# A hybrid DeltaNet and latent-attention layer on one core: latents and queries prepared inside the input projection, query tiles taken from the last prompt tile to the first

## The chip, the core and the metric

The kernel runs on one core of a Trainium2 chip. A core has a matrix engine (TensorE, PE in the rows, with its weight loads as PEld), a vector engine (VectorE, DVE), an activation engine (ScalarE, ACT), a general engine (GpSimd, POOL) and SyncE (SP), which issues most of the DMA transfers. Each engine runs its own instructions in order and waits on semaphores for the others. SBUF and PSUM are the on-chip memories; PSUM has eight banks of 512 fp32 columns in 128 partitions, called `PS` here. The metric is the device time of one execution in microseconds (us), as a median of several runs. The chip grants TensorE one of two clocks, 2.4 GHz or 1.2 GHz; the profile shows the granted clock of a stretch as a share of 2.4 GHz.

## The reference, cut to what matters

One layer for 1024 prompt tokens and 32 sample tokens with 256 cached ones. All is fp32; products that need full precision are done as three products of split operands (a high and a low part).

```python
h = rms(x) * (1 + scale) + shift                       # 1056 tokens x 1024
qkv, z_a, beta, alpha, q_raw, ckv_raw, kr_raw, z_b, g_a, g_b = split(h @ w_in)
# branch a: short convolution of qkv, gated DeltaNet over chunks, rms, silu(z_a)
# branch b: latent attention, 8 heads, q = 128 plain + 64 rotated columns per head
q_nope = rms(q[..., :128]);   q_rope = rope(rms(q[..., 128:]))
ckv = rms(ckv_raw);           kr = rope(rms(kr_raw))    # both are outputs too
k_nope = rms(ckv_all @ w_uk); v = ckv_all @ w_uv        # ckv_all, kr_all: with the cache
s = (q_nope @ k_nope + q_rope @ kr_all) * 192**-0.5     # masked by chunks of 64
o_b = softmax(s) @ v
y = x + gate * ((sigmoid(g_a)*(u_a @ w_o_dn) + sigmoid(g_b)*(u_b @ w_o_mla)) @ w_out)
```

## The kernel before

The program is written engine by engine, and a counting meeting of all five engines (`meet`, L353) parts it into passes: the projection, the latents, the attention, the DeltaNet recurrence, and the output with its branches.

**Projection** (L1898 to L1974 on TensorE). The input matrix is cut into 73 column chunks, listed in `ORDER`, two to a unit of weights. Chunk p is eight k steps of nine matmuls of 352 columns (L1964) into banks 0 to 5, three banks for even p and three for odd p. SyncE loads the weights of a unit, ScalarE makes the high part (L1769), VectorE the low part (L2061), ScalarE takes the finished chunk out of PSUM (L1789, or L1781 to L1783 for the 24 convolved chunks, whose taps VectorE applies at L2071 to L2074), and SyncE stores it to `scratch_proj`. Banks 6 and 7 serve **side jobs**: small work for the recurrence that TensorE does between the matmuls of the chunks. The dictionary `side` gives each job its slot; there are two slots per chunk, after k = 3 and after the last k. `pe_side` begins with `pe.wait_ge(s_sr, turns[job])`: a side job starts only when the job before it has been read out of banks 6 and 7, since all use the same two. The jobs are `kt` and `qt` (transposes of a tile of keys or queries of the DeltaNet), `kk` and `qk` (its products, L2002), `vt` (values) and `f1` to `f3` (joining the inverse blocks, L2010 to L2016). `S0` = 46 is the half chunk at which the first tile begins. Next to them VectorE inverts all the 64 x 64 blocks by `eliminate` (L2123 and L2126) in the 11 chunks from `W_INV` = 43, then the sample's blocks (`sample_inverse`, from L2130), then some scalars (`dve_q_scalars`), all without a break; `inverse_in` on SyncE loads what `f1` needs once that has signalled, and `F0` = 112 places the first `f1`.

**Latents** (L372 to L610). For each of 11 tiles of 128 keys: transpose the raw latent to tokens (L416), square and sum (L493), normalise and rotate (`dve_latent`, L547 to L565), store it as an output, transpose it back (L421), split it, multiply by both matrices (`pe_up`, 24 matmuls of 512 columns each, L433), and normalise (L576 to L582) and transpose back the keys (L440). Both products of keys and transposed keys use banks 4 and 5, so the product of tile t waits for the keys of tile t - 1 to be taken out. The matrices are loaded in eight slices through two buffers, each split in two steps (L520, L606).

**Attention** (L614 to L905). Nine query tiles (eight of the prompt from the first to the last, then the sample), each with 8 heads; tile i of the prompt sees 128 (i + 1) keys. A head is scores, a maximum (L871), the exponential (L784), transposes (L727), a copy (L800, L898) and the product with the values (L739). The queries of the next tile are prepared between the heads: 28 transposes (L700) through bank 7, squares (L771), sums and inverse roots (L830 to L842), the rotation on GpSimd (L813 to L823). `turn` orders these jobs, each of which waits for the read of the one before.

**Recurrence** (L1227 to L1420). Nine tiles, each with six arrays of 512 KB loaded into one of four buffers (`DQ`), and a gate tile `ZA` loaded on the same queue.

Of the kernel before, what the change touches and what calls it, by code (L numbers as in the profile page):

```python
# [34 lines left out]
NT = SEQ // P  # L35
TOK = SEQ + DEC
# [23 lines left out]
ORDER = list(range(8, 16)) + list(range(0, 8)) + [C_MISC] + list(range(16, C_MISC))  # L60
UNITS = [ORDER[n:n + 2] for n in range(0, 16, 2)] + [[C_MISC]] + [ORDER[n:n + 2] for n in range(17, NCHUNK, 2)]
# [37 lines left out]
def build(nc, a, o, scr, ctx):  # L99
# [76 lines left out]
    Pm = euf[HB:P, 512:1024].rearrange("p (h n) -> p h n", h=H)  # L176
    p1.close()
# [27 lines left out]
    s_av = sem("decay_vectors_loaded")  # L205
# [27 lines left out]
    s_edT = sem("edges_transposed")  # L233
    s_edc = sem("edge_rows_ready")
# [27 lines left out]
    NKT = NT + PAST // P + 1  # L262
# [3 lines left out]
    rotk = sb(p2, "rotk", [P, NT + 1, 2, ROPE])  # L266
# [4 lines left out]
    rotq = sb(p2, "rotq", [P, NT + 1, 2, ROPE])  # L271
# [5 lines left out]
    lat = sb(p2a, "lat", [P, KV])  # L277
    kr2 = sb(p2a, "kr2", [P, 2, ROPE])

    kvg = sb(p2a, "kvg", [P, KV])  # L280
    latT = sb(p2a, "latT", [P, KR + 1, P])
    gq = sb(p2a, "gq", [P, 2, ROPE])
    lst = sb(p2a, "lst", [P, 3, H + 2])
    lrt = sb(p2a, "lrt", [P, 2, ROPE])
    kn = sb(p2a, "kn", [P, H * HD])
    rot = kn[:, 0:(NT + 1) * ROPE].rearrange("p (t n) -> p t n", n=ROPE)
    Uraw = sb(p2a, "Uraw", [P, 2, KR, 256])
    ksq = Uraw[:, 0].rearrange("p a b -> p (a b)")
# [7 lines left out]
    qtok = sb(p2b, "qtok", [P, H, QH])  # L296
    qsq = sb(p2b, "qsq", [P, H, QH])
    qrr = sb(p2b, "qrr", [P, H, ROPE])
    qrs = sb(p2b, "qrs", [P, H, 2, ROPE], F32R)
    qrx = sb(p2b, "qrx", [P, 2, H, ROPE])  # L300
    on = sb(p2b, "on", [P, 4, P])
    ub = sb(p2b, "ub", [P, 2, 4, P])
    sb(p2b, "attention_spacer", [P, 2048])
    qraw = sb(p2b, "qraw", [P, 12, P])
    qst = sb(p2b, "qst", [P, 3, 2, H])
    amx = sb(p2b, "amx", [P, 2, 2])
    ars = sb(p2b, "ars", [P, 2, 4])
    ari = sb(p2b, "ari", [P, 4])
    p2b.close()
# [3 lines left out]
    s_tab = sem("mla_vectors_loaded")  # L313
    s_rot = sem("rotary_tables_ready")
# [5 lines left out]
    s_la = sem("latent_token_major")  # L320
# [3 lines left out]
    s_lb = sem("latent_transposed")  # L324
    s_lh = sem("latent_hi_ready")
    s_krT = sem("rotary_key_ready")
# [12 lines left out]
    s_qe = sem("q_ready")  # L339
# [19 lines left out]
    def sp_latents(sp):  # L359
        sp_lraw(sp, 0, 0)  # L360
        for i in range(2, 8):
            if i == 2:
                sp.wait_ge(s_la, 1)
                sp_lraw(sp, 1, 1)
                sp_lout(sp, 0, P, o["new_ckv_prompt"][0, 0, 0:P], o["new_krope_prompt"][0, 0, 0:P])
            if i == 4:
                sp.wait_ge(s_la, 2)
                sp_lraw(sp, 2, 2)
                sp_lout(sp, 1, P, o["new_ckv_prompt"][0, 0, P:2 * P], o["new_krope_prompt"][0, 0, P:2 * P])
            sp.wait_ge(s_ul, i - 1)  # L370
            sp_w_u(sp, i)
        with sp.Fori(2, NT) as t:  # L372
            sp.wait_ge(s_la, t + 1)
            sp_lraw(sp, t + 1, t + 1)
            sp_lout(sp, t, P, o["new_ckv_prompt"][0, 0, bass.ds(t * P, P)], o["new_krope_prompt"][0, 0, bass.ds(t * P, P)])
        for i in range(PAST // P):

            sp.wait_ge(s_lb, NT + i)
            sp.wait_ge(s_lout, 32 * NT)
            sp.dma_start(lat[:, :], a["cache_ckv"][0, 0, i * P:(i + 1) * P]).then_inc(s_lca, 16)  # L380
            for d in range(2):
                sp.dma_start(kr2[:, d], a["cache_krope"][0, 0, i * P:(i + 1) * P]).then_inc(s_lca, 16)
# [10 lines left out]
    def sp_latents_early(sp):  # L393
# [5 lines left out]
        for i in range(2):  # L399
            sp_w_u(sp, i)  # L400
# [23 lines left out]
    def pe_up(pe, slot, j, bank, done, first=False, read=None):  # L424

        for half in range(2):
            if first:
                pe.wait_ge(s_ul, 4 * (1 - j) + 2 * half + 2)
# [1835 lines left out]
```

## Time and profile before

| | us |
|---|---|
| median of 3 runs | 2021.6 |
| lowest and highest run | 2019.99, 2028.02 |
| the profiled execution, whole | 2023.3 |
| its span in the trace | 2021.5 |
| TensorE busy in the span | 1825.8 (90%) |
| VectorE busy | 919.0 (45%) |
| ScalarE busy | 623.9 (31%) |
| GpSimd busy | 241.8 (12%) |

The profile is of one execution. A busy TensorE is not one at its peak, since matmuls are pipelined. The span and the time of the whole execution differ by 1.8 us. The mean granted clock over the span was 0.949.

### The profile page before, as it was taken

To read this page: it belongs to the slowest core of one execution; us is meant where nothing else is said; L and a number is where in the kernel's file an instruction comes from. 1 tells how busy PE (TensorE), PEld (TensorE's weight loads), DVE (VectorE), ACT (ScalarE), POOL (GpSimd) and SP (SyncE) were. 2 spreads that over 40 slices of the span, in tenths; PEclk is the share of its full clock that TensorE was granted. 3 is DMA by queue.
4 is the path that set the end of the run, shared out by engine and by line. 5 is a ranking of instruction groups with operands and counts; after the bars stand their busy time and mean duration, and the time that the engine had idled before them with its cause. 6 is when DMAs were issued, how large, how long until landed. Compare 5 with 4: busy or idle time off the path is not lost. (4 is left out here: it accounts for less than half of the span.)

```text
span 2021.5 us, 28732 instructions
## 1 busy us (share of the span) xinstructions
PE 1825.8 (90%) x11162; PEld 1671.7 (83%) x11162; DVE 919.0 (45%) x1850; ACT 623.9 (31%) x1177; POOL 241.8 (12%) x193
## 2 busy tenths in 40 slices
PE   6899999999999999999976986589999776999898
PEld 2699999999999899999975774467877675999887
DVE  0554444645442798300005643456564346342333
ACT  2322224544432421222103332344433234120110
POOL 0111111334443000000000000333111000000000
PEclk9899999999999999999987998699999787999899
DMA  9222223577886733444223101122110994533321
GB/s 324 82 89 101 95 85 100 167 198 229 223 224 176 222 114 130 124 136 122 89 88 104 42 26 34 46 63 74 38 48 27 343 340 147 182 116 104 103 85 68
DMA packets 225310, 258.01 MB, mean 128 GB/s; under 512 B 41745, under 2 KB 192318, under 8 KB 225052
## 3 DMA queue, kind: packets, MB, share of 16 engines
q1 hardware_dynamic: 223756, 251.80, 39.8%
q10 hardware_dynamic: 1264, 4.39, 0.6%
q8 instruction: 86, 1.41, 0.3%
q14 instruction: 44, 0.36, 0.1%
q0 software_dynamic: 160, 0.05, 0.0%
HBM read 164.33 MB, written 91.88 MB: 127 GB/s over the span
## 5 line engine op out<-in xcount | busy, mean ns | idle before, releaser
L1964 PE MATMUL PS<-HH,WL 128*128 128x352 f32 (+1 forms) x1752 | 387.3, 329 | 4.9 <-DVE mod L2089 4.9
L1964 PE MATMUL PS<-HH,WH 128*128 128x352 f32 (+1 forms) x1752 | 379.3, 324 | 0.0
L1964 PE MATMUL PS<-HL,WH 128*128 128x352 f32 (+1 forms) x1752 | 378.8, 324 | 0.0
L1964 PEld LDWEIGHTS PS<-HH,WL 128*128 128x128 f32 (+1 forms) x1752 | 296.6, 190 | 7.2 <-issue 5.0
L1964 PEld LDWEIGHTS PS<-HH,WH 128*128 128x128 f32 (+1 forms) x1752 | 301.5, 188 | 0.3
L1964 PEld LDWEIGHTS PS<-HL,WH 128*128 128x128 f32 (+1 forms) x1752 | 298.8, 188 | 0.2
L2061 DVE TENSOR_TENSOR WL<-Wraw,WH 128x2048 fp32r<-128x2048 f32 (+1 forms) x37 | 92.9, 2512 | 190.7 <-ACT WH L1769 190.3
L1789 ACT ACTIVATE R<-PS 128x1056 f32<-128x1056 f32 (+1 forms) x49 | 51.5, 1051 | 265.7 <-PE PS L1964 265.6
L813 POOL TENSOR_TENSOR qrr<-qtok,qst 128x512 f32<-128x512 f32 x9 | 10.4, 1157 | 812.5 <-DVEq L840 812.5
L2074 DVE SCALAR_TENSOR_TENSOR R<-R,colA 128x1059 f32<-128x1059 f32 x72 | 97.2, 1349 | 5.8 <-issue 0.4
L739 PE MATMUL PS<-V,pT 128*128 128x128 f32 (+1 forms) x624 | 87.1, 283 | 12.9 <-ACT pT L800 12.7
L739 PEld LDWEIGHTS PS<-V,pT 128*128 128x128 f32 (+1 forms) x624 | 78.1, 194 | 19.3 <-ACT pT L800 17.2
L784 ACT ACTIVATE pr<-PS,amx 128x128 f32<-128x128 f32 (+8 forms) x72 | 51.4, 714 | 135.9 <-DVE amx L873 135.8
L1127 PE MATMUL PS<-FH,VL 128*128 128x352 f32 x384 | 84.1, 327 | 4.2 <-DVE FL L1106 4.2
L433 PE MATMUL PS<-UH,LL 128*128 128x512 f32 x176 | 72.9, 414 | 16.4 <-DVE UL L606 11.3
L714 PE MATMUL PS<-kT,qT 128*128 128x512 f32 (+4 forms) x208 | 85.3, 493 | 1.0 <-DVEq L854 1.0
L1127 PE MATMUL PS<-FL,VH 128*128 128x352 f32 x384 | 83.5, 326 | 0.0
L1127 PE MATMUL PS<-FH,VH 128*128 128x352 f32 x384 | 83.4, 325 | 0.0
L2071 DVE TENSOR_SCALAR R<-R,colA 128x1059 f32<-128x1059 f32 x24 | 19.9, 830 | 138.8 <-ACT R L1783 138.8
L433 PE MATMUL PS<-UL,LH 128*128 128x512 f32 x176 | 71.0, 403 | 0.0
L433 PE MATMUL PS<-UH,LH 128*128 128x512 f32 x176 | 70.5, 401 | 0.0
L1127 PEld LDWEIGHTS PS<-FH,VL 128*128 128x128 f32 x384 | 66.1, 191 | 5.0 <-issue 5.0
(303 smaller groups left out, 2922.1 us busy)
## 6 DMA issues: line engine op xcount, KB each, us to landing
scratch_proj<-R SPq DMA_DIRECT2D x72, 576.0 KB, 3.3
Wraw<-in_w_in SPq DMA_DIRECT2D x36, 1024.0 KB, 6.8
Wraw<-in_w_ada SPq DMA_DIRECT2D x12, 1024.0 KB, 6.6
job<-scratch_proj SPq DMA_DIRECT2D x18, 512.0 KB, 6.5
fr<-scratch_u SPq DMA_DIRECT2D x16, 528.0 KB, 5.1
gr<-scratch_proj SPq DMA_DIRECT2D x16, 528.0 KB, 3.6
qraw<-scratch_proj SPq DMA_DIRECT2D x9, 768.0 KB, 5.6
R<-scratch_gcum SPq DMA_DIRECT2D x9, 512.0 KB, 5.2
```

The costliest lines, as they stand in the source:

```text
L433: last = pe.matmul(PS[:, bank + half], l[:, slot, r], u[:, j, r, 512 * half:512 * half + 512], start=(r == 0 and begin), stop=(r == KR - 1 ...
L714: pe.matmul(out, qT[:, i % 2, h], kT[:, h, c:c + w], start=True, stop=False)
L739: last = pe.matmul(PS[:, 6, (h % 4) * P:(h % 4 + 1) * P], pT[0:w, x % 2, k], V[0:w, base // P + k, h * HD:(h + 1) * HD], start=(k == 0), s ...
L784: act.activation(pr[:, x % 2, 0:n], scores_of(x), ACT.Exp, bias=amx[:, x % 2, 1:2], scale=SCALE, accum_out=ars[:, x // 4 % 2, x % 4:x % 4 ...
L813: pool.tensor_tensor(qrr[:, :, :], qtok[:, :, HD:QH], r, ALU.mult)
L1127: last = pe.matmul(PS[:, 3 * (n % 2) + b, 0:TB], w[:, l % 2, k, (n % 2) * P:(n % 2) * P + P], u[:, k, b * TB:(b + 1) * TB], start=(k == 0 ...
L1789: act.activation(stage[0:m, p % 2, 0:TOK].rearrange("p (b n) -> p b n", b=3), PS[0:m, b0:b0 + 3, 0:TB], f).then_inc(s_stage, 1)
L1964: last = pe.matmul(PS[0:m, 3 * (p % 2) + b, 0:TB], w[:, u % 2, k, j * P:j * P + m], x[:, k, b * TB:(b + 1) * TB], start=(k == 0 and first) ...
L2061: dve.tensor_tensor(WL[:, u % 2, :, 0:n], Wraw[:, u % 2, :, 0:n], WH[:, u % 2, :, 0:n].bitcast(F32), ALU.subtract).then_inc(s_wlo, 1)
L2071: dve.tensor_scalar(cv, x[:, 0:XW - 3], taps[0], None, ALU.mult)
L2074: last = dve.scalar_tensor_tensor(cv, x[:, i:i + XW - 3], taps[i], cv, ALU.mult, ALU.add)
```

## The change

- **Side slots.** There are four slots per chunk instead of two, after k = 1, 3, 5 and 7. The jobs of before keep the old places (the odd slots, `at`), new jobs stand in even ones.
- **Latents in the projection.** Job `lt` transposes a latent tile to tokens, ScalarE squares it, VectorE normalises and rotates it (`latent`), and only at the end of that is the job counted as read. Job `lb`, four slots later, transposes it back; the result goes to DRAM (`scratch_latT`, `scratch_krT`). A tile begins every 6 slots from slot 124.
- **Queries in the projection.** Jobs `qa`, `qb`, `qc`, `qd` per tile, one tile every 10 slots from slot 192; sums on VectorE (`q_norms`), rotation on GpSimd (`rope`), results to DRAM (`scratch_qT`, `scratch_qrT`).
- **Room for it.** The chunk of the decay scalars moves from place 16 to 8, the latent and query chunks come before the gates, the DeltaNet tiles start at half chunk 40 instead of 46, the inverse is spread over 19 chunks from 40 on, and `F0` is 120.
- **The latent pass** reads the prepared latents, gives the key product banks 0 to 3 in turn, and has nothing left but the two products, the norms and the transposes of the keys.
- **The attention pass** only loads queries, takes the prompt tiles from the last to the first, and during its last prompt tile issues the loads of the first two recurrence tiles, for which half of `DQ` lies at another place. In the recurrence both first gate tiles are loaded ahead of the rest.

```diff
-ORDER = list(range(8, 16)) + list(range(0, 8)) + [C_MISC] + list(range(16, C_MISC))
+ORDER = list(range(8, 16)) + [C_MISC] + list(range(0, 8)) + list(range(16, 24)) + list(range(C_CKV, C_ZB)) \
+    + list(range(C_Q, C_CKV)) + list(range(C_ZA, C_Q)) + list(range(C_ZB, C_MISC))
...
     def pe_latents(pe):
...
+        for t in range(NKT):
             pe.wait_ge(s_ll, t + 1)
-            if later(t):
+            if t:
                 pe.wait_ge(s_vv, t)
...
+            pe_up(pe, t, 1, 6, s_vp)
+            if t >= 2:
+                pe.wait_ge(s_kn, t - 1)
+            pe_up(pe, t, 0, 2 * (t % 2), s_kp)
+            if t:
                 pe_keys_back(pe, t - 1)
...
+    TILES = list(range(NT - 1, -1, -1)) + [NT]
...
     def sp_attention(sp):
+        load_q(sp, 1)
         for i in range(NQ):
-            if i + 1 < NQ:
-                sp.wait_ge(s_t7, turn[("q", i, 2)] + 1)
+            if 1 <= i and i + 1 < NQ:
                 load_q(sp, i + 1)
+            if i == NQ - 2:
+                for t in range(2):
+                    load_delta(sp, t)
...
-    side = {34: ("ba", 0), 40: ("gc", 0), 42: ("gt", 0)}
-    S0 = 46
+    S0 = 40
+    def at(half_chunk):
+        return 2 * half_chunk + 1
...
-    W_INV, N_INV = 43, 11
-    F0 = 112
+    W_INV, N_INV = S0 // 2 + 20, 19
+    F0 = 120
     for t in range(NT):
         for i in range(3):
-            side[F0 + 3 * t + i] = (f"f{i + 1}", t)
+            side[at(F0 + 3 * t + i)] = (f"f{i + 1}", t)
+    L0, L_STEP, Q0, Q_STEP = 4 * 31, 6, 4 * 48, 10
+    for t in range(NKT):
+        if t <= NT:
+            side[L0 + L_STEP * t] = ("lt", t)
+        side[L0 + L_STEP * t + 4] = ("lb", t)
+    for t in range(NT + 1):
+        for i, kind in zip((0, 2, 6, 8), ("qa", "qb", "qc", "qd")):
+            side[Q0 + Q_STEP * t + i] = (kind, t)
...
-                if k == 3 and 2 * p in side:
-                    pe_side(pe, side[2 * p])
-            last.then_inc(s_chunk, 1)
-            if 2 * p + 1 in side:
-                pe_side(pe, side[2 * p + 1])
+                if k == KD - 1:
+                    last.then_inc(s_chunk, 1)
+                if k % 2 and 4 * p + k // 2 in side:
+                    pe_side(pe, side[4 * p + k // 2])
...
+        if kind == "lt":
+            act.drain()
+            act.activation(ljunk, PS[:, 6], ACT.Square, accum_out=lst[:, 0, 0:1])
+            act.drain()
+            act.activation(ljunk[:, 0:ROPE], PS[:, 7, 0:ROPE], ACT.Square, accum_out=lst[:, 0, 1:2]).then_inc(s_lsq, 1)
...
+    def latent(dve, t):
...
+        rsqrt(dve, r, lst[:, 2], lst[:, 0])
+        if t:
+            dve.wait_ge(s_lout, 32 * t)
+        dve.scalar_tensor_tensor(lat, PS[:, 6], r[:, 0:1], kvg, ALU.mult, ALU.mult)
+        dve.scalar_tensor_tensor(lrt[:, 0], PS[:, 7, 0:ROPE], r[:, 1:2], gq[:, 1], ALU.mult, ALU.mult)
...
+        dve.drain().then_inc(s_lat, 1)
+        dve.sem_inc(s_sr, 1)
```

Three places in the order of instructions. The first is TensorE in chunk 31. `PS<-job` (job `kk`) and `PS<-R,job` (job `qk`) are products of a DeltaNet tile, `PS<-HH,WL` and its like the projection's own matmuls. Before, between the two jobs:

```order
L2002 MATMUL PS<-job 128x128 x8
...
L1964 MATMUL PS<-HL,WH 128x352 x3
L1964 MATMUL PS<-HH,WH 128x352 x3
L2002 MATMUL PS<-R,job 128x128 x8
```

and now the end of that stretch, from the latent job (L1940, L1941) on:

```order
L1894 MATMUL PS<-HH,WH 128x352 x3
L1940 MATMUL PS<-cst,R 128x128 x4
L1941 MATMUL PS<-cst,R 128x64
L1894 MATMUL PS<-HH,WL 128x352 x3
L1894 MATMUL PS<-HL,WH 128x352 x3
L1894 MATMUL PS<-HH,WH 128x352 x3
L1894 MATMUL PS<-HH,WL 128x352 x3
L1894 MATMUL PS<-HL,WH 128x352 x3
L1894 MATMUL PS<-HH,WH 128x352 x3
L1928 MATMUL PS<-R,job 128x128 x8
```

Before, 12 groups of three matmuls stood between the two jobs; now the latent job stands in the middle, and six groups part it from the next user of banks 6 and 7. All nine `lt` jobs are followed by a job six groups later.

The second place is VectorE there: what it does between reading `kk` and `qk` out of PSUM (`job<-PS,hf`) and taking the differences of a tile (`hf<-R,dcy`). Before:

```order
L2165 TENSOR_TENSOR dcy<-dcy 128x8
L2175 TENSOR_TENSOR job<-PS,hf 128x1024 x2
L2084 TENSOR_SCALAR hf<-R,dcy 128x128 x8
L2152 TENSOR_REDUCE dcy<-PS 128x8
L2061 TENSOR_TENSOR WL<-Wraw,WH 128x2048
```

and now, with the 25 instructions of `latent` in the middle (the first two, the two reads of PSUM and the last four are shown):

```order
L2142 TENSOR_TENSOR job<-PS,hf 128x1024
L2016 TENSOR_TENSOR WL<-Wraw,WH 128x2048
L2151 TENSOR_SCALAR lst<-lst 128x1
L2152 TENSOR_SCALAR lst<-lst 128x1
...
L2157 SCALAR_TENSOR_TENSOR R<-PS,lst,R 128x512
L2158 SCALAR_TENSOR_TENSOR R<-PS,lst,gq 128x64
...
L2166 TENSOR_TENSOR R<-R 128x32
L2167 TENSOR_TENSOR R<-R 128x32
L2142 TENSOR_TENSOR job<-PS,hf 128x1024
L2039 TENSOR_SCALAR hf<-R,dcy 128x128 x8
```

The read of `qk` and the differences moved behind the whole latent chain.

The third place is the end of the inverse on VectorE. `hf 8x32` is the start of the sample's inverse, `keep<-` the end of the scalars, `WL` a weight split. Before, the stretch ran into weight splits only:

```order
L2061 TENSOR_TENSOR WL<-Wraw,WH 128x2048
L2130 MEMSET hf 8x32
...
L2115 MEMSET R 64x8x64 x2
...
L2143 TENSOR_SCALAR keep<-keep 128x72
L2061 TENSOR_TENSOR WL<-Wraw,WH 128x2048 x8
```

now a read of PSUM for the queries (L2132, the job `qd` of tile 4) stands behind it:

```order
L2016 TENSOR_TENSOR WL<-Wraw,WH 128x2048
L2088 MEMSET hf 8x32
...
L2073 MEMSET R 64x8x64 x2
...
L2101 TENSOR_SCALAR keep<-keep 128x72
L2132 COPY modr<-PS 128x1024
L2016 TENSOR_TENSOR WL<-Wraw,WH 128x2048
```

On TensorE that `qd` job is followed, six groups of matmuls later, by the first `f1`.

## Rows read from the trace of the kernel before

**Rows 1.** Stretches by pass: length; busy (count) per engine; granted clock; DMA share; GB/s
```profile
84.40:1046.30 961.90, 941.30 (x6094) 929.10 (x6095) 432.92 (x603) 301.70 (x451) 166.43 (x116) 0.99 0.46 141
1046.30:1253.10 206.80, 155.67 (x720) 125.48 (x717) 105.38 (x377) 61.66 (x113) 0.00 (x0) 0.89 0.19 59
1253.10:1572.30 319.20, 270.33 (x1676) 218.97 (x1676) 171.37 (x456) 130.11 (x289) 69.76 (x63) 0.92 0.18 50
1572.30:1704.30 132.00, 101.21 (x792) 96.52 (x792) 63.87 (x235) 49.68 (x234) 0.00 (x0) 0.82 0.84 289
```
**Rows 2.** TensorE's waits in the projection: total us, times, longest
```profile
PE PS L1999 <- DMA R<-scratch_proj: 6.5, 6, 1.7
...
PE PS L1992 <- DVEq L2216: 3.8, 1, 3.8
PE PS L2006 <- ACT job L1869: 3.8, 1, 3.8
```
**Rows 3.** Timeline (start, us, instruction), TensorE: eight transposes between projection matmuls
```profile
673.83 0.65 PE L1964 MATMUL PS<-HH,WH 128*128 128x352 f32 x3
674.32 1.04 PE L2006 MATMUL PS<-cst,job 128*128 128x128 f32 x8
...
675.68 0.48 PE L1964 MATMUL PS<-HL,WH 128*128 128x352 f32 x2
```
**Rows 4.** Timeline, TensorE, after the wait at L1992
```profile
331.31 1.23 PE L1964 MATMUL PS<-HH,WL 128*128 128x352 f32 x3
...
335.81 0.65 PE L1964 MATMUL PS<-HH,WH 128*128 128x352 f32 x3
```
**Rows 5.** Timeline, one latent tile from its squares to its last product
```profile
1123.09 0.60 ACT L493 ACTIVATE Uraw<-PS 128x512 f32<-128x512 f32 x1
...
1129.01 0.22 DVE L565 TENSOR_TENSOR kr<-lrt 128x64 f32<-128x64 f32 x1
```
**Rows 6.** Timeline, ScalarE: keys of tiles 0, 9, 10 (L500), values of tile 10 (L504)
```profile
1099.72 1.02 ACT L500 ACTIVATE Uraw<-PS 128x1024 f32<-128x1024 f32 x1 [4.31 <-PE PS L433]
...
1228.90 1.03 ACT L500 ACTIVATE Uraw<-PS 128x1024 f32<-128x1024 f32 x1 [5.25 <-PE PS L433]
...
1234.34 1.02 ACT L504 ACTIVATE V<-PS 128x1024 f32<-128x1024 f32 x1 [4.41 <-PE PS L433]
...
1243.16 1.02 ACT L500 ACTIVATE Uraw<-PS 128x1024 f32<-128x1024 f32 x1 [5.25 <-PE PS L433]
```
**Rows 7.** Timeline, loads of four matrix slices, and the last product half awaiting them
```profile
1078.66 8.44 SPq L391 DMA_DIRECT2D Uraw<-in_w_uk  x4
...
1094.20 0.79 PE L433 MATMUL PS<-UH,LL 128*128 128x512 f32 x1 [4.43 <-DVE UL L606]
```
**Rows 8.** Timeline, start of the attention: first query transpose, first exponential
```profile
1253.13 1.12 PE L700 MATMUL PS<-cst,qraw 128*128 128x128 f32 x4 [1.39 <-ACTq L355]
...
1283.38 0.37 ACT L784 ACTIVATE pr<-PS,amx 128x128 f32<-128x128 f32 x1
```
**Rows 9.** TensorE's waits in the attention from 1283 to 1572, at the query transposes
```profile
PE PS L700 <- DVE qrT L852: 6.0, 8, 0.8
PE PS L700 <- ACT qsq L771: 2.2, 5, 0.6
...
PE PS L700 <- POOL qrs L823: 1.2, 1, 1.2
```
**Rows 10.** Timeline, recurrence: its first product, the wait for the gates
```profile
1582.51 5.46 PE L1293 MATMUL PS<-S,DQ 128*128 128x128 f32 x24 [13.40 <-DMA DQ<-scratch_at]
...
1638.28 1.41 DVE L1396 SCALAR_TENSOR_TENSOR UA<-PS,colB,ZA 128x512 f32<-128x512 f32 x2 [10.86 <-DMA ZA<-scratch_proj]
```
**Rows 11.** Timeline, end of the inverse: sample's inverse, load for `f1`, `f1`
```profile
798.01 0.09 DVE L2130 MEMSET hf<- 8x32 f32 x1 [0.19 <-issue]
...
823.57 1.32 SPq L1571 DMA_DIRECT2D R<-scratch_ti  x2
...
828.39 0.61 PE L2010 MATMUL PS<-cst,R 64*64 64x64 f32 x8 [1.18 <-DMA R<-scratch_nl]
```

## What I expected before seeing the result

> **What bounds the kernel now.** I read the windows by pass first, then the waits of TensorE, then the timeline at the places that the change touches. The projection is the half that matters: 962 us, of which TensorE is busy 941, at clock 0.99 [rows 1]. Its waits on the side jobs are few and short; the largest are 6.5 us in six for a load and two of 3.8 us [rows 2]. VectorE and ScalarE are busy there for 433 and 302 us [rows 1], so they have room and TensorE has none. The other passes are the reverse: in the latents TensorE is idle for 51 of 206.8 us, in the attention for 49 of 319.2, in the recurrence for 31 of 132 with a DMA share of 0.84 [rows 1].
>
> So the change moves work from passes with idle time on TensorE into one without. Whatever TensorE does for it in the projection is paid in full; what comes back is the work plus the waits of the later passes. The Trainium skill (Perfetto Trace Analysis, Optimization Strategy) says that performance may be improved by interleaving regimes with different most-contended engines. The latent pass bears that out with its idle quarter, the projection does not, since the moved steps need TensorE too; if all of their cost hid there, the sum below would lose the whole first part.
>
> **What the projection pays.** A group of three matmuls takes 0.49 us, thus 0.162 for one [rows 3]. A chunk is 72 of them, 11.7 us; a slot, two k steps, is 18, 2.92 us. A job of eight transposes stands between two triples that begin 1.36 us apart, 0.87 more than the triple itself, so 0.109 for one transpose [rows 3].
>
> *Work.* Nine `lt` of 5 transposes, eleven `lb` of 5, nine tiles of queries with 28: 352 transposes x 0.109 = 38 us.
>
> *Waits behind the nine `lt`.* The job after each `lt` stands one slot later (the order of chunk 31 shows it, six groups of matmuls), but `lt` is counted as read only when VectorE has ended the whole latent. In the pass of before that chain is in the trace: squares on ScalarE begin at 1123.09, VectorE's last step ends at 1129.23 [rows 5], so 6.1 us; four more small steps and the drains of the new form make it 6.8. Less the slot of 2.92 it is 3.9 us of waiting, more where ScalarE or VectorE is in something else when `lt` lands: a decay on ScalarE, or the sums of keys ahead of it on VectorE, some 3 us at two of the tiles. Nine times 3.9 is 35, with those about 43; bounds 30 and 50.
>
> *The clock after these.* After the wait of 3.8 us at L1992 a stretch of five triples took 4.5 us (331.31 to 335.81) [rows 4], where 5 x 0.49 is 2.4: about 2 us lost at 1.2 GHz. Nine times 2 is 18; it is nothing if the low clock falls on none of them, 25 if it falls on all and on the next job's wait too. I take 18, as the row is of the same length of wait. The Trainium skill (TensorE: Matmul & The Clock Gate, What's actually happening) says that for modelling the ramp is less than 1% of a typical span. By that the term would be dropped and the sum be 18 us lower; that is one of the rivals below.
>
> *The stall before `f1`.* Before, the sample's inverse began at 798.01, the load for `f1` was issued at 823.57 once that and the scalars were through, and `f1` began at 828.39 [rows 11]: 30.4 us, at a wait of only 1.18. Now the sample's inverse stands in chunk 59 (`W_INV` 40 and 19 chunks) and begins some 5.4 us into it, behind a weight split; and `f1` of tile 0 stands at half chunk 120, that is four k steps into chunk 60. Chunk 59 with a side job of eight is 11.7 + 0.87 = 12.5 us and two slots with a job 6.7, so TensorE is there 19.2 us after the start of chunk 59. The data are there 5.4 + 30.4 = 35.8 after it. The wait is 17, with 2.5 for the clock after it and less the old 1.2: +18. The read of `qd` for tile 4 stands behind the same work on VectorE and comes at the same time, so the two don't add. Bounds 10 and 22.
>
> *Smaller ones.* The value job `vt` is read after its copies by ScalarE and is now followed after one slot by a latent job at one place; the side jobs start at half chunk 40, when the convolutions are still on VectorE to chunk 24; the waits of [rows 2] may grow by those for the new loads. No row has these; from nothing to 28, I take 14, nearest to the 14.1 us of waits that the projection has for such reasons now [rows 2].
>
> Sum: 38 + 43 + 18 + 18 + 14 = **+131**, bounds 95 to 160.
>
> **What the later passes give back.** *Latents, now 206.8.* The first keys are in PSUM at 1099.72, 53.4 us after the pass began at 1046.3, the last at 1243.16, so 14.34 us a tile [rows 6]. The values of tile 10 are there at 1234.34, 5.4 us after the keys of tile 9 at 1228.90 [rows 6], with nothing between but the 24 matmuls: that is one product. A tile with no wait for the bank is 2 x 5.4 + 8 transposes, 11.8 us: ten times 2.5 saved is 25. At the start the first latent needs no transposes and the slices come at the pace of the splits: four loads were issued over the 8.44 us from 1078.66, the last half waited for them until 1094.20 [rows 7], 3.9 us a slice. The first two slices, loaded before the pass, are split by 11 us (estimated from the same pace), six follow by 33, and a half product at the lower clock brings the first keys to 36.5: 17 saved. Less 2 for a clock that is no better at the start: **-40**, bounds 30 and 48. The load of 256 KB and the two copies of each tile lie beside its 11.8 us of matmuls, two buffers deep.
>
> *Start of the attention.* From the first query transpose to the first exponential are 30.2 us [rows 8]. With the queries loaded by the pass before, scores and a maximum are left, 7 to 8: **-22**. It costs 22 if that load is late.
>
> *Queries between heads.* Eight tiles of 28 transposes, 24 us, and TensorE's waits in them, 6.0 + 2.2 + 1.2 = 9.4 [rows 9]: **-34**, bounds 24 and 42. The order of the tiles alone moves no work; what it brings is that the last prompt tile has but one key tile.
>
> *Recurrence.* Its first product waited for the arrays until 1582.51, ten us into the pass, and the gates stopped VectorE for 10.86 [rows 10]. With two tiles loaded ahead the first wait goes, -10, and half of the second, -5, with -2 for the clock (0.82 there [rows 1]): **-17**. Above it, if the transfers at 289 GB/s [rows 1] are all that sets the pass, the loads ahead take 6.3 MB, 22 us, off it; bounds 10 and 27. But these twelve loads stand on SyncE's queue ahead of the gates (`zb`) of the last prompt tile, which needs them 12 us after its start: 22 us of transfers, less what has landed by then, is +5 and 2 for the clock, **+7**, bounds 0 and 12.
>
> Sum: -40 - 22 - 34 - 17 + 7 = **-106**, bounds -85 to -125.
>
> **Net** +131 - 106 = +25. Against the profiled execution, 2023.3, that is 2048, and against the median of the runs, 1.7 lower, 2047; the terms don't resolve single us, and I say **2045**.
>
> **The rivals.** *(a) The latent chain hides.* If the next job's TensorE wait is under 1.5 us, then 43 and 18 go and the time is 2048 - 61, about 1987. The chain in the pass before is 6.1 us long with VectorE and ScalarE idle around it [rows 5], and a slot is 2.9, which speaks against; for it, only that the drains might be shorter in the new form. Chance 0.13.
> *(b) The clock costs nothing* (the rule named above), or `f1` comes nearer to its data: 2048 - 18 = 2030, with the lower bounds of the smaller terms 2015. The row [rows 4] speaks against. About the same as before. Chance 0.2.
> *(c) Slower by more: VectorE falls behind at the start of the tiles.* Between chunks 21 and 25 it has convolutions, sums, differences and splits, and GpSimd's scaling holds back the edges for the convolutions. If it has more than the 11.7 us of a chunk to do, each chunk waits: at some 5 us in each of five chunks, and as much more clock and latent waits, 2080. It decides from the point at which VectorE's busy time in a chunk passes 11.7; before it was busy for 45% of the pass [rows 1], which leaves room, though the first tiles are denser than that. Chance 0.09.
> *(d) The gates of the last prompt tile or the first queries come late* in full: +12 and +22 in place of +7 and 0, thus 2075. Chance 0.03; it lies in the forecast's range.
> *The forecast case*, 2032 to 2076, has 0.55.
>
> **The numbers.** A measurement of this kernel tells about 0.5%, 10 us, from no change. Faster by more than that, under 2011: (a), and a part of (b), 0.16. Within: most of (b) and the lower edge of the forecast case, 0.21. Slower, over 2032: 0.63. For 8 in 10 the range reaches over (b) and a part of (a) down to 2005, and to (c) at 2080.
>
> **What would show it.** Right: nine waits of 3 to 7 us on TensorE in the projection at side jobs, released by VectorE's latent; one of about 17 us before the first `f1`; the clock of the projection down from 0.99; its length about 1090. In the latents, keys every 11.8 us and about 167 in all; the first exponential 7 to 8 us into the attention; no DMA wait at the first product of the recurrence. Wrong: a projection under 1040 (a), or over 1120 (c); a latent pass that still takes over 185; a wait for the gates longer than 12 us.

## The result and the profile after

The changed kernel takes 2064.7 us (2063.8 to 2071.9, four runs), the kernel before 2024.8 in the same comparison (2020.0 to 2029.9): a ratio of 1.020, 95% interval 1.017 to 1.024. Slower was forecast, by 25 us; it is 40. The profiled execution of after has a span of 2061.9 us, 40.4 above that of before.

The stretches by pass, in the columns of [rows 1] (length; busy of TensorE, its weight loads, VectorE, ScalarE and GpSimd; granted clock; DMA share; GB/s): projection, latents, attention, recurrence.

```profile
86.00:1218.00 1132.00, 1013.37 (x6448) 993.39 (x6448) 556.82 (x965) 351.11 (x551) 251.27 (x207) 0.95 0.47 143
1218.00:1377.20 159.20, 135.62 (x618) 111.36 (x616) 67.06 (x174) 48.91 (x53) 0.00 (x0) 0.93 0.18 60
1377.20:1627.30 250.10, 227.70 (x1424) 185.52 (x1424) 111.62 (x293) 91.69 (x218) 0.00 (x0) 0.96 0.30 96
1627.30:1745.00 117.70, 99.65 (x792) 95.30 (x792) 64.20 (x235) 49.57 (x234) 0.00 (x0) 0.88 0.81 273
```

Against [rows 1] the projection is 170 us longer (1132.0 - 961.9), the latents 48 shorter, the attention 69, the recurrence 14. So the trade went the way of the forecast, with both sides larger than forecast (+131 and -106), and the cost by more.

TensorE's waits in the projection (line, what it waited for, total us, times, longest). L1925, L1928 and L1932 are the jobs `kt`/`qt`, `kk`/`qk` and `vt`, `DVEq L2169` is the end of `latent`; L1961 is `qd`, L1965 is `f1`:

```profile
PE PS L1965 <- DVE modr L2132: 24.6, 1, 24.6
PE PS L1925 <- DVEq L2169: 20.1, 2, 14.6
PE PS L1928 <- DVEq L2169: 16.8, 4, 6.4
PE PS L1932 <- DVEq L2169: 14.7, 3, 5.9
PE PS L1961 <- POOL R L1609: 14.6, 3, 5.1
PE PS L1925 <- DMA R<-scratch_proj: 9.1, 3, 3.8
```

Nine waits behind the latents make 51.6 us. There is the one before `f1`, and a third kind that the forecast doesn't have: 14.6 us before `qd`, for the rotation on GpSimd. All the waits in this pass, without the first one of 4.9 us, which both kernels have, are 118.3 us, before 20.4.

The longest of the nine, 14.6 us, is that behind latent tile 3, whose `lt` begins at 604.60 (the expectation of c1 calls it tile 5's). VectorE and GpSimd in that stretch (start, us, instruction, and in brackets the idle time before and its end):

```profile
610.45 2.34 POOL L1577 TENSOR_TENSOR hf<-hf,cst 128x1024 f32<-128x1024 f32 x1
610.65 2.15 DVE L93 TENSOR_TENSOR lst<-lst 128x2 f32<-128x2 f32 x1
...
612.95 2.34 POOL L1579 TENSOR_TENSOR hf<-hf,cst 128x1024 f32<-128x1024 f32 x1 [0.16 <-issue]
613.11 2.19 DVE L97 SCALAR_TENSOR_TENSOR lst<-lst 128x2 f32<-128x2 f32 x1
615.24 2.34 POOL L1585 TENSOR_TENSOR modr<-job,R 128x1024 f32<-128x1024 f32 x1
615.37 2.22 DVE L93 TENSOR_TENSOR lst<-lst 128x2 f32<-128x2 f32 x1
...
618.14 0.16 DVE L93 TENSOR_TENSOR lst<-lst 128x2 f32<-128x2 f32 x1
...
623.19 1.97 PE L1925 MATMUL PS<-cst,R 128*128 128x128 f32 x8 [14.64 <-DVEq L2169]
```

An operation on two columns that takes 0.16 us takes 2.2 where one of GpSimd's of 2.34 us runs beside it, and both end within 0.2 us of each other. That happens three times in these rows, and a fourth time at 620.45 to an operation on 32 columns (2.26 us in place of 0.18): 8 us in all.

Two places behind the projection. The latents' keys come every 11.77 us, as 1333.36 and 1345.13 show, where it was 14.34 [rows 6], and the first come 33.8 us into the pass; and in the last prompt tile of the attention VectorE waits for its gates:

```profile
1251.83 1.03 ACT L455 ACTIVATE ksq<-PS 128x1024 f32<-128x1024 f32 x1 [2.92 <-PE PS L404]
...
1333.36 1.03 ACT L455 ACTIVATE ksq<-PS 128x1024 f32<-128x1024 f32 x1 [4.42 <-PE PS L404]
...
1345.13 1.03 ACT L455 ACTIVATE ksq<-PS 128x1024 f32<-128x1024 f32 x1 [4.42 <-PE PS L404]
...
1585.33 4.76 SPq L548 DMA_DIRECT2D zb<-scratch_proj  x1
...
1590.13 5.13 SPq L557 DMA_DIRECT2D scratch_u<-ub  x1
...
1595.31 0.69 SPq L548 DMA_DIRECT2D zb<-scratch_proj  x1
...
1601.02 0.69 DVE L653 TENSOR_TENSOR ub<-PS,zb 128x512 f32<-128x512 f32 x1 [12.11 <-DMA zb<-scratch_proj]
```

The twelve loads ahead were issued from 1578.49 on, each in about 0.45 us. The two transfers behind them each held SyncE for 5 us at issue, and the second half of the gates could be issued only at 1595.31.

### The profile page after: what moved, and what is told of

Its sections match the earlier page's. It is cut to its first block and busy times, and to the rows that moved or that the text cites. A ratio compares the mean times of both kernels' runs of the same rounds, so it can differ in the third digit from the quotient of the medians.

```text
span 2061.9 us, 28675 instructions
## 1 busy us (share of the span) xinstructions
PE 1830.9 (89%) x11162; PEld 1684.8 (82%) x11162; DVE 945.4 (46%) x1845; ACT 622.0 (30%) x1146; POOL 256.8 (12%) x220
## 5 line engine op out<-in xcount | busy, mean ns | idle before, releaser
L1894 PE MATMUL PS<-HH,WL 128*128 128x352 f32 (+1 forms) x1752 | 401.5, 338 | 4.9 <-DVE mod L2044 4.9
L1894 PE MATMUL PS<-HL,WH 128*128 128x352 f32 (+1 forms) x1752 | 385.9, 329 | 0.0
L1894 PE MATMUL PS<-HH,WH 128*128 128x352 f32 (+1 forms) x1752 | 384.3, 328 | 0.0
L1894 PEld LDWEIGHTS PS<-HH,WL 128*128 128x128 f32 (+1 forms) x1752 | 302.0, 195 | 7.9 <-issue 5.1
L1894 PEld LDWEIGHTS PS<-HH,WH 128*128 128x128 f32 (+1 forms) x1752 | 306.4, 191 | 0.3
L1894 PEld LDWEIGHTS PS<-HL,WH 128*128 128x128 f32 (+1 forms) x1752 | 306.1, 193 | 0.2
L2016 DVE TENSOR_TENSOR WL<-Wraw,WH 128x2048 fp32r<-128x2048 f32 (+1 forms) x37 | 88.5, 2391 | 99.6 <-ACT WH L1675 98.8
L631 ACT ACTIVATE pr<-PS,amx 128x1024 f32<-128x1024 f32 (+8 forms) x72 | 51.4, 714 | 143.2 <-DVE amx L665 143.1
L1675 ACT ACTIVATE WH<-Wraw 128x2048 fp32r<-128x2048 f32 (+1 forms) x37 | 69.8, 1889 | 2.8 <-issue 2.7
L581 PE MATMUL PS<-kT,qT 128*128 128x512 f32 (+4 forms) x176 | 67.6, 466 | 0.0
```

Of the source, the lines that this page charges most:

```text
L581: pe.matmul(out, q_of(i)[:, h], kT[:, h, c:c + w], start=True, stop=False)
L631: act.activation(pr[:, x % 2, 0:n], scores_of(x), ACT.Exp, bias=amx[:, x % 2, 1:2], scale=SCALE, accum_out=ars[:, x // 4 % 2, x % 4:x % 4 ...
L1675: act.activation(WH[:, u % 2, :, 0:n], Wraw[:, u % 2, :, 0:n], ACT.Copy).then_inc(s_whi, 1)
L1894: last = pe.matmul(PS[0:m, 3 * (p % 2) + b, 0:TB], w[:, u % 2, k, j * P:j * P + m], x[:, k, b * TB:(b + 1) * TB], start=(k == 0 and first) ...
L2016: dve.tensor_tensor(WL[:, u % 2, :, 0:n], Wraw[:, u % 2, :, 0:n], WH[:, u % 2, :, 0:n].bitcast(F32), ALU.subtract).then_inc(s_wlo, 1)
```

## The experiments

The theory (W): the projection grew by the waits at the side jobs and by the low clock behind each, all of them because the read of banks 6 and 7 stands behind long work. The rival (S): the pass is longer for the added work and traffic, and a wait that is taken away comes back at the next job.

### One cause at a time

**e1**, the latent is copied out of PSUM at once, and the job counts as read then:

```diff
         if kind == "lt":
-            act.drain()
-            act.activation(ljunk, PS[:, 6], ACT.Square, accum_out=lst[:, 0, 0:1])
+            if t:
+                act.wait_ge(s_lat, t)
+            act.activation(ljunk, PS[:, 6], ACT.Copy)
+            act.activation(lrt[:, 0], PS[:, 7, 0:ROPE], ACT.Copy).then_inc(s_sr, 1)
...
-        dve.sem_inc(s_sr, 1)
```

> ScalarE copies the latent out of banks 6 and 7 and counts the job as read at once; squares and VectorE work from SBUF. Theory W (the nine waits and the low clock after them are the cost): the nine waits of together 51.6 us behind VectorE's latent go but for some 3 us, a late copy behind ScalarE's decays, and about 18 us of low clock go with them: 2064.7 - 49 - 18 = 1998, projection about 1065. Rival S (the added transposes and the extra traffic slow the projection, and the waits only take the place of other waits): the idle time comes back at the other jobs, less than 25 us gained, over 2040.

Measured: 2025.8 us, 0.9995 of before (0.998 to 1.001). That is 39 less than after, between the two theories. The waits in the projection fell from 118.3 to 92.0, by 26 and not by 49. None is at the end of the latent any more, but two have moved to the next things in the same queues:

```profile
565.60 1.97 PE L1929 MATMUL PS<-cst,R 128*128 128x128 f32 x8 [6.89 <-ACT R L1793]
...
617.04 1.89 PE L1929 MATMUL PS<-cst,job 128*32 128x128 f32 x8 [9.21 <-DVE dcy L2114]
```

The first is ScalarE's read of an `lb`, which waits for the store of the tile before; the second the read of a `qt`, which stands on VectorE behind the same stretched latent chain. So the early read was worth 39 us by the medians, and half of the waits were not the signal's place but the queue's order. The profiled execution of e1 was the slowest of ten, 2036.6 us, and is 27 us shorter than that of after; its waits account for that. What the other executions gain beyond it no trace shows.

**e2**, the sample's inverse goes two columns at a time into the chunks of the big one, and the scalars with it:

```diff
+            if W_INV < w <= W_INV + 15:
+                for j in (2 * (w - W_INV) - 1, 2 * (w - W_INV)):
+                    eliminate(dve, Xs, Xtmp, DEC, j)
...
             if w == W_INV + N_INV:
-                dve.drain().then_inc(s_xi, 1)
-                sample_inverse(dve)
+                dve.drain().then_inc(s_xi, 4)
```

> The sample's inverse is spread, two columns a chunk, over the chunks of the big inverse, and the scalars go with it, so that the load for f1 can be issued in chunk 59 as soon as the big inverse ends. Theory W: the wait of 24.6 us before the first f1 goes, with 2.5 us of clock: 2064.7 - 27 = 2038. Rival S: the denser VectorE work beside GpSimd's rotation lengthens the waits before qd (14.6 us now) by as much as is won, or f1 still waits over 10 us for its load: over 2050.

Measured: 2034.4 us, 1.004 of before (1.002 to 1.006), 30 less than after; W said 27. The waits before `qd`, which S expected to grow, fell from 14.6 to 9.7 us. The wait before `f1` is now 1.4 us:

```profile
1005.39 0.61 PE L1965 MATMUL PS<-cst,R 64*64 64x64 f32 x8 [1.38 <-DMA R<-scratch_nl]
```

**e3**, the job `qb` at +1 in place of +2 (five tiles), `qd` at +9 in place of +8 (four tiles).

> Job qb one slot earlier for five tiles, qd one slot later for four: the rotation on GpSimd has 23 us instead of 17.5. Theory W: the three waits of together 14.6 us before qd go, with 2 us of clock each: 2064.7 - 20 = 2045. Rival P (the rotation is only slow because VectorE's inverse runs beside it, and room makes no difference as ScalarE can't read qa in one slot): new waits of 1 us before five qb, no more than 10 us gained, over 2055.

Measured: 2058.7 us, 1.016 of before (1.014 to 1.019): only 6 less than after. The waits for GpSimd went from 14.6 to 0.4 us, but `qa`, now one slot behind `qd`, waits for VectorE to read `qd`, three times and 8.7 us in all:

```profile
866.60 1.09 PE L1953 MATMUL PS<-cst,job 128*128 128x128 f32 x8 [2.14 <-DVE modr L2132]
...
938.39 1.97 PE L1953 MATMUL PS<-cst,job 128*128 128x128 f32 x8 [3.81 <-DVE modr L2132]
```

The time is the rival's (over 2055), but the reason is another: only one `qb` waits (2.1 us), and what was won before `qd` is mostly lost before `qa`.

**e4**, the three together.

> The three edits together. Theory W: the gains add, 67 + 27 + 20 = 114, so 1951, with the projection about 1018 us at clock 0.98 and its sum of TensorE waits from 123 to about 35 us. Rival S: the gains don't add, since the same low clock is counted in each: over 1975.

Measured: 2009.4 us, 0.991 of before (0.988 to 0.993). 55 less than after, where the three alone gave 39, 30 and 6. W's 1951 is missed by far, and S is right: the projection takes 1077 us at clock 0.97, with 74 us of waits. Of the missing 20 the waits show two parts. The three before `qa` are 7.8, 6.7 and 6.6 us, 21 in all where e3 alone had 8.7; that VectorE is fuller there with the sample's columns spread is my reading, no run parts it. And the 5 us that e2 alone took from the waits before `qd` are counted again in e3:

```profile
831.73 1.97 PE L1957 MATMUL PS<-cst,job 128*128 128x128 f32 x8 [7.76 <-DVE modr L2134]
```

### GpSimd and VectorE beside each other

**c1** leaves out most of GpSimd's scaling: from the second DeltaNet tile on, its five operations take one head of eight.

> The changed kernel with GpSimd's five scaling operations of each DeltaNet tile but the first on one head in place of eight (what they scale is left unscaled for the other heads; all waits stand). Theory P (GpSimd holds back VectorE's small operations with two SBUF inputs): no small operation of the latent takes over 0.5 us, the wait of 14.6 us behind tile 5's latent is 7 to 8. Rival D (they were held back by something else, a DMA or the stores): still over 12.

Measured in one run, 2054.9 us. The same chain:

```profile
602.99 0.16 DVE L95 SCALAR_TENSOR_TENSOR lst<-lst 128x2 f32<-128x2 f32 x1
...
604.63 0.16 DVE L97 SCALAR_TENSOR_TENSOR lst<-lst 128x2 f32<-128x2 f32 x1
608.22 0.75 DVE L2158 SCALAR_TENSOR_TENSOR R<-PS,lst,R 128x512 f32<-128x512 f32 x1 [3.42 <-DMA out_new_krope_prompt<-R]
```

No small operation is long. Tile 3's wait is 9.7 us, not the 7 to 8 of theory P: what is left has a wait of 3.4 us for the stores of the tile before, which the long operations had covered. The nine waits behind the latents are 41.3 us in all, 10 less than in after, and so is the time. The Trainium skill (SBUF — State Buffer, Who interferes with whom) has VectorE and GpSimd share one port pair under an exclusive lock, and lets an operation of VectorE with two SBUF inputs, as the four long ones are, contend with a GpSimd operation that reads SBUF. The rows fit: the small ones last until GpSimd's end. One with a single input was held as well (the `TENSOR_SCALAR` at 574.33 in after, 2.21 us beside GpSimd's of 2.37). That it is this port no run here tells from another thing that the two share.

**c2** leaves out the elimination steps of the big inverse.

> The changed kernel without the elimination steps of the big inverse (the inverse blocks are left as they were loaded). Theory P: GpSimd's rotation takes 10 us in place of 17 in the first three tiles, like in the later ones, and the waits before qd (14.6 us in three) are gone; the wait before f1 stays over 15, since the sample's inverse stands where it did. Rival D (the first tiles are slow from DMA traffic): the rotation still takes over 15 us.

Measured in one run, 2039.5 us. The waits before `qd` are gone, the one before `f1` is 24.5. The first tile's rotation, from its first to its last operation, in c2:

```profile
836.97 1.05 POOL L1596 TENSOR_TENSOR job<-job,qst 128x512 f32<-128x512 f32 x1 [167.07 <-DVEq L2179]
...
847.56 1.30 POOL L1609 TENSOR_TENSOR R<-job,R 128x512 fp32r<-128x512 f32 x1
```

and in after:

```profile
840.60 1.04 POOL L1596 TENSOR_TENSOR job<-job,qst 128x512 f32<-128x512 f32 x1 [168.54 <-DVEq L2181]
...
856.41 1.26 POOL L1609 TENSOR_TENSOR R<-job,R 128x512 fp32r<-128x512 f32 x1
```

11.9 us against 17.1; the next two tiles take 10.0 and 10.0 against 16.2 and 13.8. Held back in turn, GpSimd is what made the 14.6 us.

### Deferring VectorE's part

**e6** adds two edits to e4: ScalarE reads `qd`, and VectorE does its latent only behind the read of the next side job.

> The three edits of before, and two more: ScalarE reads the job qd, not VectorE, and VectorE does its latent only after the read of the side job behind it. Theory Q (what is left is that a read stands in VectorE's queue behind long work): the three waits of 6.6 to 7.8 us before qa go, and the one of 9.2 us before kt is under 3; with 2 us of clock each 21 + 7 + 7, so 2009.4 - 35 = 1974. Rival S (a wait taken away at one job comes back at the next): over 1995.

Measured: 2012.5 us, 0.994 of before (0.992 to 0.995), 3 more than e4. The waits that theory Q named did go: none before `qa` is for VectorE any more, and the one of 9.2 us is gone. But its time of 1974 fell and S is right, since the second job of a latent (`lb`) now waits for a read that stands on VectorE behind the deferred latent: 9.7 us in the first row, 5.4 in the second, and one of 8.4.

```profile
534.09 1.11 PE L1956 MATMUL PS<-cst,R 128*128 128x128 f32 x4 [9.66 <-DVE dcy L2120]
...
628.87 1.12 PE L1956 MATMUL PS<-cst,R 128*128 128x128 f32 x4 [5.37 <-DVE dcy L2120]
```

### The attention: order and preload

**e5** is the changed kernel with the tiles ascending.

> The changed kernel with the prompt tiles from the first to the last. The forecast's term: the gates of the last prompt tile come late behind the preloaded arrays only when that tile is short, so a wait of 5 to 12 us in the attention goes and the kernel is 0 to 7 us faster, if the late gates cost anything. Rival (the order serves to cover the loads of the next tile's queries and of the arrays): ascending, the first tiles are too short for their loads and it is 2 to 8 us slower.

Measured: 2050.3 us, 1.012 of before (1.009 to 1.014), so the descending order costs 14 us, twice the most that the forecast's term allowed. The wait for the gates isn't there: the last prompt tile takes 40 us and not 15, which covers the twelve loads.

**e8** keeps the descending order and issues the gates ahead of the arrays.

```diff
             for g in range(2):
...
+            if i == NQ - 2:
+                for t in range(2):
+                    load_delta(sp, t)
```

> The changed kernel, tiles from the last to the first, but the gates of the last prompt tile are loaded ahead of the twelve preloaded arrays. Theory G (the descending order costs because the gates queue behind the preload): the wait of 12.1 us in the attention goes, 2064.7 - 12 to 14 = 2051, like the ascending order. Rival O (the order itself costs, by short tiles at the end that don't cover the sample's work, or the arrays now come late to the recurrence): over 2058, with a new wait at the recurrence's first product.

Measured: 2055.7 us, 1.015 of before (1.013 to 1.018), 9 less than after. The 12.1 us are gone; for the sample's gates, the next in the queue, VectorE waits 3.1 us and TensorE behind it 2.2:

```profile
1609.44 0.69 DVE L653 TENSOR_TENSOR ub<-PS,zb 128x512 f32<-128x512 f32 x1 [3.14 <-DMA zb<-scratch_proj]
```

Theory G holds for some two thirds of the 14. Of the other 5 us between e8 and e5 the traces place most at the start of the attention: with the eight-key tile first, 7.6 us pass from the first score to the first exponential (1380.81 to 1388.44 in e8), with the one-key tile first 3.3 (1379.06 to 1382.40 in e5).

**e9** leaves out the preload.

> The changed kernel without the preload: the arrays of the first two recurrence tiles are loaded after the meeting, behind the gate tiles. Theory G: the 12.1 us in the attention go, and the recurrence waits again for its first arrays, 10 to 12 us before its first product and about 5 more behind it: within 5 us of 2064.7. Rival (the loads are what bounds the recurrence, so every byte moved out counts): 22 us are lost there and 12 won, about 2075.

Measured: 2068.8 us, 1.021 of before (1.018 to 1.023), 13 more than e8, and 4 more than after, which the runs of both (2064 to 2072) don't tell apart. The recurrence waits again:

```profile
1635.69 5.32 PE L1080 MATMUL PS<-S,DQhigh 128*128 128x128 f32 x24 [17.36 <-DMA DQhigh<-scratch_at]
```

So the preload is worth 13 us, of which late gates took back 9 in the changed kernel.

### A version that beats both

**e7** has the edits of e1 to e3, `qd` read by ScalarE, VectorE's latent where it was, and the ascending order. Of e6 it keeps this:

```diff
+        if kind == "qd":
+            if t:
+                act.wait_ge(s_qrs, 16 * t)
+            act.activation(qrTs.rearrange("p (b n) -> p b n", n=512), PS[:, 6:8], ACT.Copy).then_inc(s_sr, 1)
```

> The three edits (early read of the latents, the inverse spread, room for the rotation), with qd read by ScalarE, VectorE's latent at its old place, and the prompt tiles from the first to the last. Theory Q: the three waits of 6.6 to 7.8 us before qa go with some 6 us of low clock, and the order gives 14 as it did alone: 2009.4 - 27 - 14 = 1968, under the kernel before by 2.8%. Rival S (waits come back elsewhere): 1985 to 2000.

Measured: 1980.5 us, 0.978 of before (0.975 to 0.980). It is 45 us faster than before and 84 faster than the change as it came, and 12 short of what I expected. The waits in its projection are 61.4 us: the long ones of e1 (7.2 and 9.2) still stand, and one of 4.8 us for GpSimd and one of 4.0 for VectorE at the queries:

```profile
855.38 1.94 PE L1969 MATMUL PS<-cst,R 128*128 128x128 f32 x8 [4.80 <-POOL R L1609]
...
916.10 1.94 PE L1965 MATMUL PS<-cst,R 128*128 128x128 f32 x8 [3.99 <-DVE R L2182]
```

**e10** moves the store of a latent's transposes forward on SyncE.

> As e7, and SyncE stores a latent's transposes ahead of the DeltaNet tile's loads and stores of that chunk. Theory L (ScalarE's read of a latent's second job waits 7 us for a store that SyncE issues late): the wait of 7 us before kt goes, 5 to 9 us faster than e7. Rival (the store waits for the queue and not for its place): within 3 us of e7.

Measured: 1983.1 us, 0.979 of before (0.977 to 0.981), the same as e7. The wait of 7.2 us is gone, and the next `lt` waits 3.4 us for its load, which comes later for it, and others grow by 1 to 2 us; the sum of waits is 64.4. Theory L is right about the one wait and wrong about the time. Here S is right: a wait taken from one place in a full queue comes back.

## Why the prediction was too small

The direction and the account (paid in the projection, given back later) held. The size is wrong, since the projection was forecast at +131 and measured +170. That the time is off by only some 15 us is in part luck: the later passes gave back 131 us and not 106, and the two misses went against each other. The projection by its terms, in us:

| term | forecast | measured |
|---|---|---|
| waits behind the nine `lt` | 43 | 51.6 |
| wait before `f1`, less before | 16 | 23.4 |
| waits before `qd` | 0 | 14.6 |
| other waits, more than before | 14 | 8.3 |
| work of the added transposes | 38 | 41 |
| low clock behind waits, more than before | 20 | 29 |
| not placed | | 2 |

*The step that failed outright* is the one on the queries, which were costed at 28 transposes a tile and no wait: they wait 14.6 us, and their three waits are among those that the term on the clock left out. Six slots, 17.5 us, part `qb` from `qd`, and sums and rotation have to fit in. The rotation had to be timed under the load that it would get: 17.1 us beside the inverse, 11.9 without it (c2).

*Behind the latents* eight of the nine waits are 3.3 to 6.4 us, as said. The forecast allowed some 7 us at the two worst tiles; tile 3's wait is 14.6. It had ScalarE's decays in it (3.3 us in the trace), but timed VectorE's chain by [rows 5], taken in a pass where GpSimd does nothing. In the projection the same steps meet GpSimd's scaling, which lengthens four of them by 8 us; without it (c1) the wait is 9.7, of which 3.4 are for the stores.

*`f1`.* The wait was put at 17 us and is 24.6. From the sample's first step to `f1` it was put at 30.4 us, as in [rows 11], and is 35.1:

```profile
996.75 0.09 DVE L2088 MEMSET hf<- 8x32 f32 x1 [0.19 <-issue]
...
1025.99 1.29 SPq L1378 DMA_DIRECT2D R<-scratch_ti  x2
...
1030.60 1.23 DVE L2132 COPY modr<-PS 128x1024 f32<-128x1024 f32 x1 [0.19 <-issue]
```

The load is issued 29.2 us after the first step, before 25.6, because the early columns ran beside a rotation of GpSimd; and the read of `qd`, which stands behind the scalars, ended the wait, some 1 us after the data if the load took the 4.8 us of before (823.57 to 828.39). The forecast named that read, and took it to come at the same time as the load. The rest is that VectorE began 9.1 us into chunk 59, behind the sums and the scaling of a query tile and a weight split of 3.4 us, and not 5.4. (The forecast read [rows 11] as if the load was issued behind the scalars; before, it was issued as the first of them began, and they ran beside it. The 30.4 us are the same by either reading.) That the stall is an error of placing and no price of the change, e2 shows.

*The clock.* The forecast took 2 us for each of nine waits and 2.5 for `f1`, 20 in all. What one costs shows behind the wait of 14.6 us (TensorE, the job and then the projection's triples):

```profile
623.19 1.97 PE L1925 MATMUL PS<-cst,R 128*128 128x128 f32 x8 [14.64 <-DVEq L2169]
624.81 1.23 PE L1894 MATMUL PS<-HH,WL 128*128 128x352 f32 x3
625.84 1.08 PE L1894 MATMUL PS<-HL,WH 128*128 128x352 f32 x3
626.72 1.08 PE L1894 MATMUL PS<-HH,WH 128*128 128x352 f32 x3
627.60 0.86 PE L1894 MATMUL PS<-HH,WL 128*128 128x352 f32 x3
628.30 0.65 PE L1894 MATMUL PS<-HL,WH 128*128 128x352 f32 x3
```

From start to start the job takes 1.62 us and not 0.8, three triples 2.79 and not 1.46, the fourth 0.7 and not 0.49: 2.4 us lost. The price of one was right, the count wasn't. There are 25 waits over 0.25 us in the pass, and 17 of them are followed by such rows: eight behind the latents, three at the queries, the one before `f1`, and five at jobs that wait for a load, for ScalarE or for VectorE's decays. Each loses 1.4 to 2.9 us from start to start, 2.1 in the mean and 36 in all. The kernel before has three such waits, with 6 us, so the clock costs 29 us more where the forecast had 20 for ten waits. Over the projection the granted clock is 0.95, before 0.99. The Trainium skill (TensorE: Matmul & The Clock Gate, What's actually happening) puts the penalty of the ramp, for modelling, under 1% of a typical kernel span; here it is 36 us, 1.7% of the span and 3% of this pass, and the measurement decides.

*The work.* By the starts of the triples around jobs that don't wait, an `lt` costs 0.85 us, an `lb` 0.55 and a query tile 3.05, together 41 us. The forecast had 38, with an `lt` at 0.55.

*Given back.* The latents gave 48 and not 40: the keys' period was forecast at 11.8 and is 11.77, the first keys at 36.5 and are at 33.8; the rest is at the clock and the tail. The start of the attention gave 21, forecast 22. The gates took 12.1, forecast 5 and 2 more for the clock, with a bound at 12. The forecast took the order alone to move no work; e5 and e8 show some 4 us more at the start of the attention. The queries between the heads were forecast at 34. With both orders ascending the eight prompt tiles, first exponential to first exponential, take 206 us in e5 and took 260 before: 54 (in after, with the wait for the gates, 217). The failed step is the bound of work plus waits at the transposes [rows 9]. The shortest tile, one key tile and eight heads, took 22.5 us with the jobs at clock 0.74 and takes 11.2 without:

```profile
1283.40:1305.90 22.50, 15.09 (x82) 12.93 (x83) 12.11 (x42) 8.50 (x30) 7.61 (x7) 0.74 0.22 59
```

and in e5:

```profile
1382.40:1393.60 11.20, 9.02 (x54) 8.04 (x55) 5.60 (x24) 4.84 (x24) 0.00 (x0) 0.82 0.55 186
```

The jobs had also put themselves between a head's steps on ScalarE and VectorE (busy 8.5 and 12.1 us before, 4.8 and 5.6 now), and TensorE ran at a lower clock, which no row of TensorE's waits at the transposes holds. How the 11 us part between the two no run shows. The sample's tile gave 4 more. The recurrence gave 14, forecast 17: the wait of 13.4 us for its first arrays is gone, and one of 4.4 for VectorE's work on the state stands there.

Of the rivals, (a), (b) and (c) did not come: the latent chain hides only if its signal is moved, as in e1, and even then it gives 39 us and not 61. Of rival (d), put at 0.03, one half came, the gates late in full; the first queries were there, with the first exponential 9.2 us into the attention. Two of the forecast's own signs of being wrong are in the trace: a projection over 1120 us, which it had tied to (c), though TensorE's only wait at the projection's own matmuls is the first, and a wait for the gates over 12.

## What to carry to other kernels

Work that is moved into a pass whose engine is full is free only if the full engine neither does it nor waits for it: for each job look up who reads its bank, what stands ahead of that read in the reader's queue, and how many slots there are until the next. Time a chain from a stretch with the same neighbours: vector work timed while GpSimd was idle was 8 us too short here, in one chain. Count the low clock behind every wait of the pass, not only behind those that the change is expected to add. And a load that is issued early pushes back whatever small load comes next on the queue, so that what the next few microseconds need goes first.

## What the runs showed of the hardware

Operations of VectorE on two columns last 2.2 us in place of 0.16 beside GpSimd's of 2.34 us (after, and not in c1). GpSimd's rotation takes 17.1 us in place of 11.9 beside VectorE's eliminations (after and c2), and these take 1.5 to 1.7 us there in place of 1.15 alone: each of the two engines holds back the other.

SyncE's issue of a transfer takes about 0.45 us in these rows; behind the twelve loads and one store two issues took 4.8 and 5.1 us, in e8 5.3 and 4.6, and the issue behind them could begin only then.

Whether a wait is followed by the low clock differs from one to the next when it is short. In the projection of after all ten waits of 4.2 us and more are (without the pass's first), of the eleven from 2.3 to 3.8 us seven are, and of the four under 1.7 us none is. The low rows can begin later than the job that waited. Behind the wait of 3.8 us the eight transposes themselves take 1.06 us, and the triples after them 1.08, which is 1.2 GHz; behind the one of 3.4 nothing is slow:

```profile
493.75 1.06 PE L1925 MATMUL PS<-cst,job 128*128 128x128 f32 x8 [3.78 <-DMA R<-scratch_proj]
494.57 0.92 PE L1894 MATMUL PS<-HH,WL 128*128 128x352 f32 x3
495.29 1.08 PE L1894 MATMUL PS<-HL,WH 128*128 128x352 f32 x3
...
708.45 1.09 PE L1932 MATMUL PS<-cst,job 128*128 128x128 f32 x8 [3.38 <-DVEq L2169]
709.29 0.73 PE L1894 MATMUL PS<-HH,WL 128*128 128x352 f32 x3
```

So a count by the duration of the job alone misses some of them.
